# Down products of the dense feed-forwards by one level of Strassen's scheme, behind all gate and up groups

### Which function is being tuned?

```python
def swiglu(x, wg, wu, wd):                    # ffn0
    return (silu(x @ wg) * (x @ wu)) @ wd     # wg, wu 1024x2816, wd 2816x1024

def swiglu_ffn(u, w_in, w_out):               # sffn0, sffn1
    gate, up = jnp.split(u @ w_in, 2, axis=-1)
    return (silu(gate) * up) @ w_out

def hgrn2_mixer(u, w_in, ...):                # w_in 1024x4096
    q_raw, f_raw, v, g = (u @ w_in) in four parts
    log_f = log(lb + (1 - lb) * sigmoid(f_raw)); k = (1 - lb) * sigmoid(-f_raw); q = silu(q_raw)
    ...

def second_block(x, c, ...):
    for layer in range(2):
        mod = silu(c) @ ada_w[layer] + ada_b[layer]      # ada_w[layer] 1024x6144
        sh1, sc1, g1, sh2, sc2, g2 = jnp.split(mod, 6, axis=-1)
        u = rms_norm(h, ...) * (1 + sc1) + sh1
        h = h + (1 + g1) * rms_norm(mixer(u), ...)
        u = rms_norm(h, ...) * (1 + sc2) + sh2
        h = h + (1 + g2) * rms_norm(swiglu_ffn(u, ...), ...)
```

### What was edited?

In the three dense feed-forwards all six gate and up groups now run back to back, and all hidden tiles are kept (`hid_all`). Behind them the down product runs as one product of 2x2 blocks over 22 hidden tiles, in six pieces of 4 tiles (the last of 2), each by the seven block products; VectorE forms the sums of weights and of hidden tiles per piece and puts the result together from the accumulators (`down_out_dve`). The square sums of the norm behind it are added by TensorE instead of VectorE, for these three norms. The modulation units go through 3 buffers (4 before), and `ADA_AT` names the slab behind which each is loaded; a unit waits until the one three before it is used. The sums of weights keep their place on VectorE: early for the second group, otherwise behind the hidden tile of the group before. Queries and forget gates of the second model go by the seven products too; their activations then read the finished sums. The experts' feed-forward keeps its order.

```diff
-                    linear("hq", w, 0, D)
-                    linear("hf", w, D, D)
+                    quad("hq", w, 0)
+                    quad("hf", w, D)
...
+        def dense_slabs():
+
+            ups = [(e, piece) for e in range(DENSE_E) for g in range(3) for piece in UP_QUAD(g)]
+            return ups + [(0, ("d", t, 2)) for t in range(0, DENSE_T, 2)]
...
-            return area(4, 1024), area(5, 512), area(3.5, 512), area(5.5, 512), area(3, 512)
+            return area(6, 1024), area(5.5, 512), area(7, 512), area(7.5, 512), area(8, 512)
+
+        hid_all = area(0, DENSE_T * T).rearrange("p (a t) -> p a t", t=T)
...
-        def quad_up_dve(dve, name, e, g, before_last=None):
+        def quad_up_dve(dve, name, e, g, before_last=None, after_last=None):
...
+            if after_last is not None:
+                after_last()
...
+        DOWN_GROUPS = [(t, min(4, DENSE_T - t)) for t in range(0, DENSE_T, 4)]
+        N_DOWN = len(DOWN_GROUPS)
+        DOWN_SEQ = [("raw", 0), ("raw", 1), ("rest", 0), ("raw", 2), ("rest", 1), ("raw", 3), ("rest", 2), ("rest", 3),
+                    ("raw", 4), ("raw", 5)]
+        DOWN_SEQ += [("both", q) for q in ("P6", "P5", "P4", "P3", "P7")]
+        P4_LAST = ("both", "P4")
...
+        def dense_down_pe(pe, name):
+            d0 = N_DOWN * DENSE.index(name)
+            G = QUAD0[name] + 3 * DENSE_E
+            ffn_at[name][1].extend(take_unit(pe, f"{name}{w}") for w in ("y0", "y1"))
+            banks = down_banks(name)
+
+            def product(what, i):
+                A11, A12, A21, A22 = down_weights(name, i)
+                (B11, B12), (B21, B22) = down_tokens(i)
+                T1, T2, T3, T4 = down_t(i)
+                S1, S2, S3, S4 = down_s(i)
+                w, x_ = {"P1": (A11, B11), "P2": (A12, B21), "P3": (S4, B22), "P4": (A22, T4), "P5": (S1, T1),
+                         "P6": (S2, T2), "P7": (S3, T3)}[what]
+                for m in range(4):
+                    for k in range(DOWN_GROUPS[i][1] // 2):
+                        mm = pe.matmul(banks[what][:, m * P:(m + 1) * P], w[:, k, m * P:(m + 1) * P], x_[:, k, :],
+                                       start=(i + m + k == 0), stop=True, skip_group_check=True)
+                return mm
+
+            for what, i in DOWN_SEQ:
+                if what == "raw":
+                    t_last = DOWN_GROUPS[i][0] + DOWN_GROUPS[i][1] - 1
+                    pe.wait_ge(hid_out, GROUP0[name] + t_last // FE * 3 + t_last % FE // 4 + 2)
+                    for m in range(down_slab(name, i), down_slab(name, i) + (DOWN_GROUPS[i][1] + 1) // 2):
+                        slab_wait(pe, m)
+                    if i == 0:
+                        pe.wait_ge(quad_out, QUADS * G - 1)
+                    product("P1", i)
+                    mm = product("P2", i)
+                elif what == "rest":
+                    pe.wait_ge(d_tok, d0 + i + 1)
+                    product("P4", i)
+                    pe.wait_ge(d_sum, d0 + i + 1)
+                    product("P5", i).then_inc(tick(slab_used, 2), 2)
+                    product("P6", i)
+                    product("P7", i)
+                    if i == 0:
+                        pe.wait_ge(quad_out, QUADS * G)
+                    mm = product("P3", i)
+                else:
+                    for j in (N_DOWN - 2, N_DOWN - 1):
+                        pe.wait_ge(d_tok, d0 + j + 1)
+                        pe.wait_ge(d_sum, d0 + j + 1)
+                        mm = product(i, j)
+                        if i == "P4":
+                            mm.then_inc(tick(slab_used, (DOWN_GROUPS[j][1] + 1) // 2), (DOWN_GROUPS[j][1] + 1) // 2)
+                if (what, i) != P4_LAST:
+                    mm.then_inc(tick(down_phase), 1)
...
-        ADA_COLS = 6 * KT // DENSE_E
-        ADA_B, ADA_N = 4, 2
-        ADA_QUADS = ADA_COLS // (ADA_B * ADA_N)
-        ADA_J = (5, 11, 17)
-        assert len(ADA_J) == ADA_QUADS == len(GROUPS)
-        ADA_STAGE = ADA_B * (1 + ADA_QUADS * DENSE_E)
-        ada_slab = [area(6 + 2 * k, ADA_N * D).rearrange("p (n c) -> p n c", c=D) for k in range(ADA_B)]
-        cond_row = area(14, D)
-        ada_cols = area(15, 6 * KT).rearrange("p (e n) -> p e n", n=ADA_COLS)
+        ADA_B, ADA_N = 3, 2
+        ADA_UNITS = 6 * KT // ADA_N
+        ADA_PART = (0, 3, 7, 11, 15, 18)
+        ADA_AT = [4 * (g + 1) + (3 if u >= a + 3 else 1) for g, (a, b) in enumerate(zip(ADA_PART, ADA_PART[1:])) for u in range(a, b)]
+        ADA_AT += [25, 25, 25, 29, 29, 31]
+        assert len(ADA_AT) == ADA_UNITS and ADA_UNITS % ADA_B == 0
+        ADA_STAGE = ADA_B + ADA_UNITS
+        ada_slab = [area(8.5 + 2 * k, ADA_N * D).rearrange("p (n c) -> p n c", c=D) for k in range(ADA_B)]
+        cond_row = area(14.5, D)
+        ada_cols = area(15.5, 6 * KT)
...
-            experts_pe(pe, name)
+            for e in range(e_count):
+                for g in range(3):
+                    quad_up_pe(pe, name, e, g)
+            dense_down_pe(pe, name)
...
-            quad_loop_dve(dve, name, e_count, (lambda e, g: ada_sum_dve(dve, name, e, g)) if name in ADA_IN else None)
-            last[0] = (hid_out, ticks[id(hid_out)])
-            free(f"{name}gate")
-            free(f"{name}up")
+
+            def modulation(u0, u1):
+                if name in ADA_IN:
+                    for u in range(u0, u1):
+                        ada_sum_dve(dve, name, u)
+
+            groups = [(e, g) for e in range(e_count) for g in range(3)]
+            for i, (e, g) in enumerate(groups):
+                if i + 1 == len(groups):
+                    quad_up_dve(dve, name, e, g, lambda: (down_tokens_dve(dve, name, 0), down_tokens_dve(dve, name, 1)),
+                                lambda: down_sums_dve(dve, name, 0))
+                    break
+                following = groups[i + 1]
+                quad_up_dve(dve, name, e, g, None if i else lambda: sums_dve(dve, name, *following, 0))
+                if i:
+                    sums_dve(dve, name, *following, 0)
+                sums_dve(dve, name, *following, 1)
+                modulation(ADA_PART[i], ADA_PART[i + 1])
+            down_sums_dve(dve, name, 1)
+            modulation(18, 20)
+            for i in range(2, N_DOWN):
+                down_tokens_dve(dve, name, i)
+                down_sums_dve(dve, name, i)
+                if i in (2, 3):
+                    modulation(2 * i + 16, 2 * i + 18)
             if name in ADA_IN:
                 ada_bias_dve(dve, name)
-            if name[0] == "s":
-                return
-            add_h(dve, [f"{name}y{j}" for j in range(2)], "ple" + name[-1])
+            down_out_dve(dve, name)
...
+        def down_tokens_dve(dve, name, i):
+
+            (B11, B12), (B21, B22) = down_tokens(i)
+            T1, T2, T3, T4 = down_t(i)
+            t_last = DOWN_GROUPS[i][0] + DOWN_GROUPS[i][1] - 1
+            dve.wait_ge(hid_out, GROUP0[name] + t_last // FE * 3 + t_last % FE // 4 + 2)
+            if i >= 2:
+                dve.wait_ge(down_phase, down_at(name, "rest", i - 2))
+            else:
+                last_up = QUAD0[name] + 3 * DENSE_E - 1
+                dve.wait_ge(up_phase, C_PHASES * last_up + quad_order(name, DENSE_E - 1, 2).index("P7") + 1)
+            dstep(dve, dve.tensor_tensor(T1, B12, B11, ALU.subtract))
+            dstep(dve, dve.tensor_tensor(T2, B22, T1, ALU.subtract))
+            dve.tensor_tensor(T4, T2, B21, ALU.subtract)
+            dve.tensor_tensor(T3, B22, B12, ALU.subtract).then_inc(tick(d_tok), 1)
+
+        def down_sums_dve(dve, name, i):
+
+            A11, A12, A21, A22 = down_weights(name, i)
+            S1, S2, S3, S4 = down_s(i)
+            if i >= 2:
+                dve.wait_ge(down_phase, down_at(name, "rest", i - 2))
+            else:
+                dve.wait_ge(up_phase, C_PHASES * (QUAD0[name] + 3 * DENSE_E))
+            for m in range(down_slab(name, i), down_slab(name, i) + (DOWN_GROUPS[i][1] + 1) // 2):
+                slab_wait(dve, m)
+            dstep(dve, dve.tensor_tensor(S1, A21, A22, ALU.add))
+            dstep(dve, dve.tensor_tensor(S2, S1, A11, ALU.subtract))
+            dve.tensor_tensor(S3, A11, A21, ALU.subtract)
+            dve.tensor_tensor(S4, A12, S2, ALU.subtract).then_inc(tick(d_sum), 1)
...
+        def down_out_dve(dve, name):
+
+            banks = {q: v.rearrange("p (m t) -> p m t", t=P) for q, v in down_banks(name).items()}
+            n = DENSE.index(name)
+            into = name == "ffn0"
+            dst = h if into else y_of
+            out_sem = h_new if into else y_new
+            y11, y12, y21, y22 = (block_of(dst, i) for i in range(4))
+            dve.wait_ge(y_copy, n + 1)
+            dve.wait_ge(down_phase, down_at(name, "raw", N_DOWN - 1))
+            if into:
+                dstep(dve, dve.tensor_tensor(y11, y11, y_snap, ALU.add))
+            dve.tensor_tensor(y11, y11 if into else y_snap, banks["P2"], ALU.add).then_inc(tick(out_sem), 1)
```

(196 more changed lines are left out.)

32 lines of the change are left out of this document (16 added, 16 removed).

### What did one profiled run look like?

How to read it: one execution, slowest core, us unless ns; L and a number is a source line. 1 busy time by engine, 2 the same in 40 slices (tenths; PEclk the granted TensorE clock), 3 DMA queues, 4 the chain that set the end, 5 groups by cost and what they waited for, 6 DMA issues and landing times.

```text
span 2953.2 us, 37266 instructions
## 1 busy us (share of the span) xinstructions
PE 2795.8 (95%) x16494; PEld 2390.8 (81%) x16494; DVE 1136.0 (38%) x1622; ACT 473.0 (16%) x742; POOL 174.8 (6%) x155
## 2 busy tenths in 40 slices
PE   8999899999999989999999999889699899997998
PEld 5768788999686878899997887676699777766997
DVE  5443324664544222453320000227555541236332
ACT  1251111001135111100000000112210111112101
POOL 0002210000001220000000000000000010000000
PEclk9999999999999999899999999989799999998999
DMA  7432225776443222344547878533277634431441
GB/s 258 143 119 81 72 72 207 264 271 224 147 153 114 72 72 75 142 144 150 178 150 233 290 270 276 193 105 124 66 276 291 244 118 140 135 122 58 168 168 64
DMA packets 211952, 476.10 MB, mean 161 GB/s; under 512 B 7632, under 2 KB 36944, under 8 KB 211536
## 3 DMA queue, kind: packets, MB, share of 16 engines
q1 hardware_dynamic: 211216, 472.26, 46.2%
q10 hardware_dynamic: 576, 1.46, 0.1%
HBM read 472.64 MB, written 1.05 MB: 160 GB/s over the span
## 4 chain that ended last, share of the span: by engine, by line
PE 83%; issue 10%; DVE 4%; ACT 1%; DMA 1%; POOL 1%; SPq 0%; POOLq 0%; DVEq 0%; ACTq 0%
PE ps L450 28%; PE ps L1570 16%; PE ps L1711 9%; PE ps L1898 7%; PE ps L503 6%; PE ps L1927 3%; PE ps L462 3%; PE ps L1080 1%; PE ps L1091 1%; PE ps L1087 1%; PE ps L1937 1%; PE ps L1870 0%; PE ps L2332 0%; PE ps L700 0%; DVE h L2281 0%
## 5 line engine op out<-in xcount | busy, mean ns | idle before, releaser
L450 PE MATMUL ps<-uT,ring 128*128 128x256 f32 x2816 | 631.2, 383 | 21.6 <-DMA ring<-in_w_in 9.8
L450 PEld LDWEIGHTS ps<-uT,ring 128*128 128x128 f32 x2816 | 537.0, 192 | 99.0 <-issue 15.6
L1711 PE MATMUL ps<-work,ring 128*128 128x256 f32 x1584 | 345.7, 379 | 0.0
L1711 PEld LDWEIGHTS ps<-work,ring 128*128 128x128 f32 x1584 | 299.2, 190 | 39.7
L1898 PEld LDWEIGHTS ps<-work,ring 128*128 128x128 f32 x1760 | 198.6, 192 | 5.1 <-issue 4.8
L1898 PE MATMUL ps<-work,ring 128*128 128x128 f32 (+4 forms) x1760 | 198.4, 275 | 0.0
L1570 PE MATMUL ps<-uT,ring 128*128 128x128 f32 x1584 | 190.9, 280 | 3.2 <-ACT uT L823 2.5
L1570 PEld LDWEIGHTS ps<-uT,ring 128*128 128x128 f32 x1584 | 187.9, 197 | 6.3 <-issue 5.3
L450 PE MATMUL ps<-xn,ring 128*128 128x256 f32 x768 | 173.5, 384 | 9.5 <-issue 6.9
L1570 PE MATMUL ps<-xn,work 128*128 128x128 f32 x1584 | 179.8, 275 | 0.0
L1570 PEld LDWEIGHTS ps<-xn,work 128*128 128x128 f32 x1584 | 178.3, 192 | 0.0
(11 more groups left out here) (388 smaller groups left out, 3276.6 us busy)
## 6 DMA issues: line engine op xcount, KB each, us to landing
ring<-in_w_in SPq DMA_DIRECT2D x72, 1024.0 KB, 5.0
work<-in_ada_w SPq DMA_DIRECT2D x48, 1024.0 KB, 9.4
ring<-in_exp_w_down SPq DMA_DIRECT2D x40, 1024.0 KB, 5.0
ring<-in_attn_w_in SPq DMA_DIRECT2D x36, 1024.0 KB, 5.0
ring<-in_exp_w_gate SPq DMA_DIRECT2D x32, 1024.0 KB, 5.3
ring<-in_exp_w_up SPq DMA_DIRECT2D x32, 1024.0 KB, 6.9
ring<-in_ffn_w_in SPq DMA_DIRECT2D x32, 1024.0 KB, 6.6
ring<-in_ffn_w_out SPq DMA_DIRECT2D x20, 1024.0 KB, 5.0
```

Source lines behind the costliest of these rows:

```text
L450: mm = pe.matmul(acc[:, m * T:(m + 1) * T], w[:, k, m * P:(m + 1) * P], src[:, half * 4 + k, :], start=(half == 0 and k == 0 and m % 2 == ...
L1711: mm = pe.matmul(bank[2 + n // 4][:, n % 4 * T:(n % 4 + 1) * T], w[:, k, n * P:(n + 1) * P], hid[g][:, t0 + k, :], start=False, stop=True, ...
```

### How fast was the old version?

| | us |
|---|---|
| median of 3 runs | 2954.96 (2951.11 to 2956.54) |
| the profiled execution, its own time | 2955.03 |
| its span in the trace | 2953.2 |

### Faster or slower?

Change in run time: +2.0%.

| | before | after |
|---|---|---|
| median, us | 2955.08 (4 runs) | 3013.11 (4 runs, 3009.82 to 3018.41) |
| ratio, 95% interval | | 1.0200 (1.0182 to 1.0218) |
| the profiled execution, its own time | 2955.03 | 3009.82 |
| its span in the trace | 2953.2 | 3008.0 |

The account below looks back on a forecast made before the run. TensorE was taken to bound the dense feed-forwards. 2955 - 25.7 (products) + 19 (seams) + 50 (late slabs) + 2 us (later gates) = 3000 us, range 2944 to 3030; chances 0.27 faster, 0.08 within 0.2%, 0.65 slower.

Parts of the forecast that it names:

- weight slabs behind waiting modulation loads: In the two stages streaming modulation weights, SyncE waits for buffers and delays weight slabs: about 35 us more per stage.
- The rate: Transfers in the two modulation-streaming stages: four modulation loads and one slab, 5.2 MB, run at 306 GB/s, 3.4 us per MB.
- The discount on it: Late slabs in two stages: 70 us reckoned, 50 taken, since the queue might smooth part of it out.
- The saving in products: Down products of the dense feed-forwards: 76.8 us per stage become 69.9 by Strassen, 6.9 saved three times, 20.7 us.
- The seams without down work: Between gate/up groups, VectorE's 12.2 us exceed three products' 10.9: 0.8 to 2.1 us each, 6.4 per stage, 19 in three.
- Queries and forget gates: Their products by one level of Strassen: 2 x (27.9 - 25.4) = 5 us saved.
- later gates: Gates that reach VectorE later: 2 us lost.

### Why was the prediction right?

The forecast was 3000 us, slower, in a range of 2944 to 3030; the kernel took 3013.

**The main cause: weight slabs behind waiting modulation loads. Right.** The prediction said that SyncE would stand at a modulation load until VectorE had used a buffer, that the second weight slabs of the next group would come 27 us after a group's sums, and that three seams (the places between two gate and up groups) of each of the two stages that stream modulation weights would lose 9 to 14 us and a down group 5 us. In the trace of ffn0 the sums for the third group ended at 545.4 us and the slab landed at 569.8, 24.4 us later; SyncE had issued it only at 555.4, behind four modulation loads that each waited for a buffer. TensorE waited 9.2, 5.5 and 5.1 us at the three seams and 3.4 us in the down product of ffn0, 23.1 us in all, and 23.9 us in sffn0. That it is the order and not the bytes was shown by issuing the modulation loads two slabs later, with every byte still moved: the kernel fell from 3013 to 2964.5 us, 11 us above the kernel before that ran beside it, so 47 of the 58 us were the order's. Without the transfers of all but the first three modulation units of a stage it took 2959.8 us, hardly less.

**Part of a seam's price was the clock.** The prediction took the lost time as waiting. A part is slower work behind the wait: the 32 records behind the 9.2 us wait took 6.60 us and not 3.74, at a granted clock of 0.53 in 570 to 576 us. Over the waits for slabs of ffn0 such excess adds up to 8.9 us (2.86 + 1.52 + 2.65 + 0.19 + 1.70, each against 3.74 or 2.84 us for the same records at full clock). In sffn0 it is 8.4 us.

**The rate was misread.** The prediction divided the 5.2 MB of five loads by the 17.1 us from the first issue to the last landing and took 306 GB/s, 3.4 us per MB. In that stretch of the kernel before, the transfer engines were full and moved 400 GB/s:

```profile
600.63:617.74 17.11, 17.11 (x119) 16.10 (x118) 3.77 (x5) 1.65 (x2) 0.00 (x0) 1.00 1.04 400
```

They also carried slabs issued shortly before and behind these five, which the division left out. In the changed kernel a full queue moved 397 GB/s. With it the slab came 24.4 us after the sums and not 27, and the waits were shorter than forecast. This error and the one on the clock nearly cancelled, which is luck: 35 us per stage were reckoned, and 23 us of waits and 9 of slow work came in ffn0, 24 and 8 in sffn0.

**The discount on it: a fair size for another reason.** The sum by rows was 70 us for the two stages, of which the prediction took 50 in case the queue smoothed it. The queue did not smooth it: the waits for slabs and the slow work behind them came to 64 us. But they covered another loss that the prediction counted besides, the waits for weight sums: with the streaming these were 2.3 and 1.9 us in the two stages, and without the transfers 6.0 in each. So, with the transfers taken away, the kernel regained 53 us (3013.1 to 2959.8) and not 64, near the 50. That the discount met this is luck.

**The saving in products: right.** Forecast were 6.9 us for each down product. In sffn1 it fell from 76.0 us (13.8 + 13.8 + 10.4 + 13.8 + 24.2) to 68.8 us, 7.2 less.

**The seams without down work: right in size where they could show.** Forecast were 6.4 us of waits for weight sums per stage; sffn1 waited 6.0 us at P6, the block product that needs the weight sums. With slower records behind these waits (the gate and up products took 142.1 us of TensorE, 140.2 before) that ate its saving: 224.5 us against 224.2. In the two other stages only 2.3 and 1.9 us showed, as the late slabs hid the rest; with the loads moved, 5.7 and 5.8 us were there. Forming two sums earlier in every group took the wait away, and sffn1 then took 215.9 us, 8.3 below the kernel before; 7.2 of these are the products and some 1 the norm behind them. So the scheme itself gains what was reckoned, once VectorE's order follows it.

**Queries and forget gates: right but for a wait.** Forecast were 5 us saved and 2 us lost. The stretch of the four projections went from 105.7 us (1932.89 to 2038.59) to 102.0 (1963.39 to 2065.42), 3.7 less, with 1.3 us of waiting for a weight sum in it. The other 2.7 us of the layer's gain lie behind the projections (91.6 us before, 88.9 after), mostly in work that the change left alone: 48 small products took 7.7 us there instead of 10.2. They are no gain of the change, since with the modulation loads moved that part took 92.5 us, and the whole layer gained 2.3 us instead of 6.4. The 2 us for later gates cannot be told apart from this.

**What was left out of the sum: the norm behind ffn0.** Its square sums now are 32 records on TensorE, 3.63 us, where 8 took 1.0 us. TensorE has other products at that place, so it pays for them. From the end of the down product to the spread of the norm's factor it took 19.1 us, 14.7 before; some 2.7 of these 4.4 us are the added records, and 1.7 the 16 records behind them (5.39 us against 3.70), at a granted clock of 0.67, which the kernel with the moved loads did not lose: there the same piece took 17.4 us. In the two other stages, where TensorE has nothing else to do at that place, the way from the down product to the spread became some 1 us shorter (6.4 to 5.3 us).

**What stays open.** With the loads moved and the sums early the kernel took 2950.1 us, 3.4 below the kernel before, although the products alone save some 25. The traces name part of what still eats it. The second piece of the down product waits 4.2 us in ffn0 and 4.0 in sffn0 for a weight slab behind three modulation loads that were not moved, and the 32 records behind these waits took 5.3 and 6.5 us instead of 3.7. The norm behind ffn0 adds its 4.4 us. Without the transfers the wait in the down product was gone; moving these three loads too, or putting back the norm's sums, was not tried.

### What carries over to other kernels?

Work that seems to be mere load on the busiest engine may be what gives the other engines and the load queue their time. Before such filler is moved out from between two stages, add up for each seam what the second engine and the queue still have to do until the next stage's last operand is there, against the products that are left to cover it. In a queue that issues in order, a load that must wait for a buffer holds back every load behind it; put loads whose place is free already ahead of it, and look for a stretch of idle transfer engines followed by a full one, which tells a fault of order from a lack of rate.

### What did the runs show of the hardware?

- TensorE's clock fell behind waits of several us and came back while it worked. The granted clock was 0.77 in the 10 us in which it mostly waited and 0.53, near the lower of its two levels of 1.2 and 2.4 GHz, in the next 6 us, and 1.00 after that. A wait of 9.2 us so cost 12.1 us, with the 2.9 us by which the records behind it were slower. Behind waits of 1.9 us for weight sums 72 records took 8.28 us in one case and 9.90 in another, 8.20 without a wait. The Trainium skill, "TensorE: Matmul & The Clock Gate", section "What's actually happening", has the clock gated by how busy the engine has been, with these two levels; the trace agrees.
- One queue of 1 MB loads moved 397 to 405 GB/s over 10 us when enough of them stood in it, and 400 GB/s over 17 us in the kernel before. It moved 329 GB/s in 548 to 556 us of the changed kernel, where SyncE still issued loads one by one behind VectorE. The Trainium skill, "DMA: Bandwidth & Descriptors", section "Where 436 GB/s comes from", puts the limit of the ports at 435 GB/s; the measured rates stay below it. The same section has loads from HBM bound at about 358 GB/s for a core; the loads here, from HBM and with one core at work, went faster, and the measurement decides.
